# Sparse attention branch of a decoder layer: the high parts of six weight tiles made by ScalarE instead of GpSimd

## Chip, cores and metric

The kernel runs as one program on the 8 cores of one Trainium2 chip. Its time is the device time of the slowest core, in microseconds. All times below are of one profiled execution unless a median of runs is named.

## The reference, cut to what matters

One layer of a decoder over 1024 tokens of width 1024: `x += W_o( sum_m sigmoid(g_m(h)) * P_m(mixer_m(h)) )` with `h = RMSNorm(x)`, then `x += W_down(relu(W_up(RMSNorm(x)))**2)`. There are three mixers: gated linear attention, stick-breaking attention and a sparse attention. The sparse one has a compressed, a selected and a window branch:

```python
s = einsum(q, k_cmp) * scale + bias;  p = masked_softmax(s)          # compressed, 63 blocks
o_cmp = p @ v_cmp;  imp = p.sum(heads) summed over each selection block
_, sel = lax.top_k(score(imp), 8)                                    # 8 of 16 blocks of 64 keys
o_slc = softmax(q @ k[sel] + bias) @ v[sel];  o_win = softmax(q @ k[last 512] + bias) @ v
o = g0 * o_cmp + g1 * o_slc + g2 * o_win
```

All in float32. `proj = h @ w_in[l]` feeds all mixers; its columns "sv" are the values of the stick-breaking attention.

## The kernel before

**Split products.** Each large product is made of three matmuls in the chip's reduced format: every weight tile of 128 x 1024 (a "slot") is loaded into a `stage` buffer and split into a high part `wh` and a low part `wl = stage - wh`; the activations are split once into `hH` and `hL`. A product unit (`product_unit`, matmuls at line 302) multiplies `wh` by `hH`, `wh` by `hL` and `wl` by `hH`, for two blocks of the contraction, six matmuls to one bank of PSUM. The last unit of a slot signals `w_used`. `high(eng, s)` (line 265 on GpSimd, 267 on ScalarE, in both cases after waiting for the load and for `w_used` of the slot that had this pair of buffers before) makes the high part; `low(eng, s)` (line 279) waits for `w_high` and makes the low part; `product_unit` waits for `w_low`. `load` on SyncE waits for the low part of the slot that had the stage buffer before. Until the last value slot there are three pairs of buffers, so a slot's high part can be made once the slot three places ahead of it is used up.

**The stage around the change.** `sparse_attention` runs 19 steps. A unit of attention is "cmp" (all heads, step 0), "win" or "slc" of one head; they come in the order cmp, win 0, win 1, slc 0, slc 1, win 2, win 3, slc 2, slc 3, and so on. In step s TensorE makes the scores of unit s (lines 1572 to 1580), turns the probabilities of unit s-1 in two parts (`turn`, lines 1598 and 1602; the `pen` of the block choice at line 1594, in step 3), multiplies unit s-2 with its values (1610, 1619) and turns the result back (1625). Between these stand product units in an order written out by hand (`FILL`, `steps`): four units in steps 0 and 1, two in step 2, five in step 3, two in each later one. They compute first the remaining values, products SV[0] and SV[1], four slots each. The first two of these eight slots are split ahead of the stage; the other six are called value slots 1 to 6 here. TensorE first needs value slot 1 in step 2, slot 2 in step 3, slot 3 in step 4, slot 4 in step 6, slot 5 in step 8 and slot 6 in step 10.

**ScalarE** in step s: `taken` of the first part of unit s-1 (copy of the turned probabilities, line 1719 or 1724, which signals `t_out`), the exponentials of unit s (line 1750 or 1755), the first of `highs[s]`, `taken` of the second part, then values' high parts, finished products and the other `highs`. **VectorE** in step s: in step 1 the normalisation of the compressed probabilities (1816 to 1822); the sum of scores and bias with its row maximum (`front`, 1799, 1803); in step 2 the copy of the compressed output (1861) and the block choice (`choose`, lines 1828 to 1838, a chain in which each instruction waits for the one before); `factor` (1810, 1812); the sum of the output (1855); the low parts of the turned probabilities (`turn_low`, 1843); adding up (1866). TensorE's turn of `pen` waits for `choose` and for both `turn_low` of unit 1, the second of which stands behind `choose` on VectorE. **GpSimd** runs one list: for each of the value slots its high and its low part, then the low parts of later slots, whose high parts are ScalarE's. **SyncE** issues loads of later slots in `load`'s order, between loads of the bias tables.

Of the kernel before, what the change touches and what calls it, by code (L numbers as in the profile page):

```python
# [73 lines left out]
def with_dim(ap, axis, count):  # L74

    dims = [list(d) for d in ap.ap]
    dims.insert(axis, [0, count])
    return bass.AP(ap.tensor, ap.offset, dims)


def build(nc, x, w, out):
    ctx = ExitStack()
    with ctx:
# [147 lines left out]
        def staged(x_):  # L231

            return run(x_).rearrange("p (k n) -> p k n", k=2)
# [18 lines left out]
        def high(eng, s):  # L252

            if s >= len(slots) or slots[s].g.whole:
                return
            x_ = slots[s]
            n = x_.g.ncols
            eng.wait_ge(w_loaded[x_.stage], x_.loaded)
            if x_.part_before is not None:
                eng.wait_ge(w_used, x_.part_before + 1)  # L260
            elif x_.part >= PAIRS[0]:
                eng.wait_ge(w_used, late)
            src, dst = staged(x_), WH[x_.part][:, :, 0:n]
            if eng is nc.gpsimd:
                ins = eng.tensor_tensor(dst, src, with_dim(with_dim(one[:, 0], 1, 2), 2, n), ALU.mult)  # L265
            elif eng is nc.scalar:
                ins = eng.copy(dst, src)  # L267
            else:
                ins = eng.tensor_copy(dst, src)
            ins.then_inc(w_high[x_.part], 1)  # L270

        def low(eng, s):

            if s >= len(slots) or slots[s].g.whole:
                return
            x_ = slots[s]
            n = x_.g.ncols
            eng.wait_ge(w_high[x_.part], x_.split)
            eng.tensor_tensor(WL[x_.part][:, :, 0:n], staged(x_),  # L279
                              WH[x_.part][:, :, 0:n].bitcast(F32), ALU.subtract).then_inc(w_low[x_.part], 1)  # L280
# [92 lines left out]
        SPLITS_AHEAD = {"kv": 1, "gla": 2, "nsa": 5, "sb": 6, "ffn": 0}  # L373
# [14 lines left out]
        late = len(slots)  # L388
# [22 lines left out]
        def block_slots(name, before, ahead):  # L411

            start = block_end[before] + ahead[before] if before else 0
            return range(start, block_end[name] + ahead[name])
# [1034 lines left out]
        def sparse_attention(block, output_low, queries_low):  # L1449
# [32 lines left out]
            for u, (kind, h) in enumerate(units):  # L1482
                for n, (_, a, m) in enumerate(pieces[first_piece[u]:first_piece[u + 1]] if kind != "cmp" else [(0, 0, 4), (0, 4, 4)]):
                    turn_of[u, n] = len(turns)
                    turns.append((u, a, m))
                if u == 1:
                    turn_of["pen"] = len(turns)
                    turns.append(("pen", 0, 0))
            last_turn = {u: turn_of[u, 1] for u in range(N)}
            split_turns = [n for n, (u, _, _) in enumerate(turns) if u != "pen" and units[u][0] != "cmp"]  # L1490
            lows_until = [sum(m < n for m in split_turns) for n in range(len(turns) + 1)]

# [11 lines left out]
            steps, highs = [[] for _ in range(N + 2)], [[] for _ in range(N + 2)]  # L1504
# [13 lines left out]
                highs[last_values + n * (N + 2 - last_values) // len(split_here[2:])].append(s_)  # L1518
            highs[N].append(highs[N + 1].pop(0))
            by_vector = highs[N] + highs[N + 1]  # L1520
            lows_here = {N + 1: by_vector}
            ends = [[(g, i) for g, j, i in st if j == g.nslots - 1 and g is not EARLY[1]] for st in steps]

            @block.sync
            def _(sp):
                todo = list(block_slots("nsa", "gla", LOADS_AHEAD))

                def slots_in(n):
                    for s in todo[:n]:
                        load(sp, s)  # L1530
                    del todo[:n]

                slots_in(4)
                for h in range(2, NH):
                    sp.wait_ge(added, first_piece[LAST_TABLE_USE[h - 2] + 1])
                    load_table(sp, table[h % 2], h, t_in[h % 2])
                    if h % 2:
                        slots_in((0, 3, 1, len(todo))[h // 2])

            @block.gpsimd  # L1540
            def _(pool):
                pool.wait_ge(ex_in, 16)
                for s in block_slots("nsa", "gla", SPLITS_AHEAD):
                    if s < late:
                        high(pool, s)
                    if s not in by_vector:
                        low(pool, s)

            @block.tensor
            def _(pe):  # L1550
                pe.wait_ge(ex_in, 16)

                def scores(u):
                    kind, h = units[u]
                    for n in range(first_piece[u], first_piece[u + 1]):
                        _, a, m = pieces[n]
                        b = bank[SCORES[n % 2]]
                        if n >= 2:
                            pe.wait_ge(added, n - 1)
                        if kind == "cmp":  # L1560
                            pe.wait_ge(output_low, 1)
                            pe.wait_ge(queries_low, 2)
                            pe.matmul(b[:, :], identb[:, :], with_dim(cmpmaskb[:, :], 1, NH), start=True, stop=True)
                            for h in range(NH):
                                dst = b[:, h * 64:(h + 1) * 64]
                                pe.matmul(dst, qS[:, h, :], kcH[:, :], start=False, stop=True, skip_group_check=True)
                                last = pe.matmul(dst, qS[:, h, :], kcL[:, :], start=False, stop=True, skip_group_check=True)
                            last.then_inc(scores_full, 1)
                            continue
                        br = 1 if kind == "win" else 0  # L1570
                        dst, cols = b[:, 0:m * P], slice(a * P, (a + m) * P)
                        pe.matmul(dst, qS[:, h, :], kH[br][:, cols], start=True, stop=False)  # L1572
                        if kind == "slc":
                            if n == first_piece[u]:
                                pe.wait_ge(qp_ok, 1 + h // (NH // 2))
                            last = pe.matmul(dst, qP[:, h % (NH // 2), :], kL[0][0:64 + NSEL, cols], start=False, stop=True)  # L1576
                        else:
                            last = pe.matmul(dst, qS[:, h, :], kL[1][:, cols], start=False, stop=a != 0)
                        if kind == "win" and a == 0:
                            last = pe.matmul(dst, identb[:, :], windowb[:, :], start=False, stop=True)  # L1580
                        last.then_inc(scores_full, 1)
# [806 lines left out]
        with nc.Block() as block:  # L2388
            project_keys_values_decays(block)
            used, output_low, queries_low = gla_and_compression(block)  # L2390
            give_back(used)
            sparse = sparse_attention(block, output_low, queries_low)
            stick = stick_breaking(block, *sparse)
            merge_and_mlp(block, *stick)
# [84 lines left out]
```

## Time and profile before

| | us |
|---|---|
| median of 3 runs (lowest, highest) | 515.62 (515.59, 517.38) |
| the profiled execution, its own time | 514.79 |
| its span, first to last instruction (core 7, the slowest) | 513.0 |
| spans of the other cores | 510.6 to 512.1 |
| TensorE busy (share) | 501.9 (98%) |
| GpSimd busy, of it high parts x15 and low parts x28 | 98.3, 28.8 and 67.5 |

"PE" is TensorE's matmuls, "PEld" its weight loads, DVE is VectorE, ACT ScalarE, POOL GpSimd. A row of the timeline has start, duration, engine, line, operation, output<-input with shape, and in brackets the idle time before it with what ended it. A row of waits has the waiting engine and line, whom it waited for, the total, the number of times and the longest. A row of windows has the stretch, its length, busy time of each engine with the number of instructions, the granted TensorE clock (1.00 is 2.4 GHz, 0.50 would be 1.2 GHz), the DMA share and GB/s. A step of the sparse stage is 5 to 6 us long after step 3; the stage begins at about 230 us on core 7.

### The profile page before, as it was taken

What the parts mean: (1) busy time and instruction counts of PE and PEld (TensorE: products, weight loads), DVE (VectorE), ACT (ScalarE), POOL (GpSimd) and SP (SyncE); (2) the same over time, 40 slices, a digit from 0 to 9 for tenths busy, and PEclk for the clock granted to TensorE, in tenths of its full rate; (3) what the DMA queues carried; (4) which work ended last, traced back from release to release, by engine and by line L of the source; (5) the groups of instructions that cost most, each with busy time, mean ns of one, the idle gap of its engine ahead of it and who ended that gap; (6) DMA issues with size and microseconds to landing.
All of it is one profiled execution on the core that took longest, in us unless ns stands there. A gap on an engine that the chain in (4) does not pass through costs nothing.

```text
span 513.0 us, 6915 instructions; the slowest of 8 cores (510.6 to 513.0 us)
## 1 busy us (share of the span) xinstructions
PE 501.9 (98%) x2553; PEld 411.3 (80%) x2553; DVE 370.9 (72%) x509; ACT 315.6 (62%) x454; POOL 98.3 (19%) x52
## 2 busy tenths in 40 slices
PE   8999999979999999999999999998999999999997
PEld 5998876867888888778888888887987677888885
DVE  3976799777433703837777786769898889998993
ACT  3946896768310232431354458797998669988880
POOL 1000000000003636655543118930000000000000
PEclk9999999989999999999999999999999999999999
DMA  8960746795624221252052219959989999999931
GB/s 240 320 241 1 213 156 209 208 276 178 214 85 106 74 83 42 87 165 67 16 167 80 84 41 231 353 176 302 333 276 309 348 341 333 344 330 336 327 129 41
DMA packets 30461, 100.88 MB, mean 197 GB/s; under 512 B 5643, under 2 KB 5899, under 8 KB 30428
## 3 DMA queue, kind: packets, MB, share of 16 engines
q1 hardware_dynamic: 30428, 100.45, 61.3%
q8 instruction: 20, 0.33, 0.3%
q14 instruction: 13, 0.11, 0.1%
HBM read 98.79 MB, written 0.60 MB: 194 GB/s over the span
## 4 chain that ended last, share of the span: by engine, by line
PE 81%; DVE 7%; ACT 5%; DMA 3%; issue 2%; SPq 0%; ACTq 0%; DVEq 0%
PE bank L302 61%; PE bank L1602 2%; PE bank L1619 2%; DVE wl L279 2%; ACT wh L267 2%; DMA xt<-xt 2%; DMA w<-nsa_wk 2%; PE bank L318 1%; PE bank L1572 1%; PE bank L1202 1%; PE bank L642 1%; PE bank L1576 1%; PE bank L644 1%; PE bank L1909 1%; PE bank L1991 1%
## 5 line engine op out<-in xcount | busy, mean ns | idle before, releaser
L279 DVE TENSOR_TENSOR wl<-stage,wh 128x1024 fp32r<-128x1024 f32 (+1 forms) x127 | 149.6, 1216 | 30.5 <-ACT wh L267 30.0
L267 ACT CAST wh<-stage 128x1024 fp32r<-128x1024 f32 (+1 forms) x140 | 141.8, 1044 | 37.2 <-PE bank L302 37.1
L302 PE MATMUL bank<-wh,hH 128*128 128x512 f32 (+2 forms) x272 | 106.3, 391 | 0.8 <-DVE hL L942 0.4
L302 PE MATMUL bank<-wh,hL 128*128 128x512 f32 (+2 forms) x272 | 103.1, 379 | 0.0
L302 PE MATMUL bank<-wl,hH 128*128 128x512 f32 (+2 forms) x272 | 102.7, 378 | 0.0
L279 POOL TENSOR_TENSOR wl<-stage,wh 128x1024 fp32r<-128x1024 f32 x28 | 67.5, 2423 | 29.0 <-ACT wh L267 27.8
L265 POOL TENSOR_TENSOR wh<-stage,one 128x1024 fp32r<-128x1024 f32 x15 | 28.8, 1917 | 209.4 <-PE bank L302 209.4
L302 PEld LDWEIGHTS bank<-wh,hH 128*128 128x128 f32 x272 | 51.7, 190 | 12.8 <-DVE wl L279 2.6
L302 PEld LDWEIGHTS bank<-wl,hH 128*128 128x128 f32 x272 | 51.5, 189 | 8.9
L302 PEld LDWEIGHTS bank<-wh,hL 128*128 128x128 f32 x272 | 51.6, 190 | 6.6 <-issue 0.2
L302 PE MATMUL bank<-hH,wh 128*128 128x512 f32 x128 | 51.5, 402 | 0.4 <-DVE wl L279 0.4
L302 PE MATMUL bank<-hH,wl 128*128 128x512 f32 x128 | 50.0, 391 | 0.0
L302 PE MATMUL bank<-hL,wh 128*128 128x512 f32 x128 | 50.0, 390 | 0.0
L1724 ACT CAST pT<-bank 128x512 fp32r<-128x512 f32 (+1 forms) x32 | 16.2, 507 | 38.0 <-PE bank L1602 37.9
L302 PEld LDWEIGHTS bank<-hH,wh 128*128 128x128 f32 x128 | 24.0, 188 | 6.0 <-DVE wl L279 0.9
L302 PEld LDWEIGHTS bank<-hH,wl 128*128 128x128 f32 x128 | 24.0, 188 | 5.2
L302 PEld LDWEIGHTS bank<-hL,wh 128*128 128x128 f32 x128 | 24.1, 188 | 4.5
L302 PE MATMUL bank<-wh,h2H 128*128 128x512 f32 x64 | 26.0, 406 | 0.1
L302 PE MATMUL bank<-wl,h2H 128*128 128x512 f32 x64 | 25.1, 392 | 0.0
L302 PE MATMUL bank<-wh,uH 128*128 128x512 f32 x64 | 25.0, 391 | 0.0
L302 PE MATMUL bank<-wh,h2L 128*128 128x512 f32 x64 | 25.0, 390 | 0.0
L302 PE MATMUL bank<-wl,uH 128*128 128x512 f32 x64 | 24.9, 389 | 0.0
(334 smaller groups left out, 869.4 us busy)
## 6 DMA issues: line engine op xcount, KB each, us to landing
stage<-w_up SPq DMA_DIRECT2D x32, 512.0 KB, 17.9
stage<-w_down SPq DMA_DIRECT2D x32, 512.0 KB, 18.6
stage<-w_mg SPq DMA_DIRECT2D x24, 512.0 KB, 7.5
stage<-w_gv SPq DMA_DIRECT2D x8, 512.0 KB, 8.5
stage<-w_gk SPq DMA_DIRECT2D x8, 512.0 KB, 5.6
stage<-w_sk SPq DMA_DIRECT2D x8, 512.0 KB, 3.5
stage<-w_sv SPq DMA_DIRECT2D x8, 512.0 KB, 3.4
table<-bias_rev SPq DMA_DIRECT2D x8, 512.0 KB, 4.9
```

The lines of the kernel that those rows point to most:

```text
L265: ins = eng.tensor_tensor(dst, src, with_dim(with_dim(one[:, 0], 1, 2), 2, n), ALU.mult)
L267: ins = eng.copy(dst, src)
L279: eng.tensor_tensor(WL[x_.part][:, :, 0:n], staged(x_), WH[x_.part][:, :, 0:n].bitcast(F32), ALU.subtract).then_inc(w_low[x_.part], 1)
L302: last = pe.matmul(dst, lhs, rhs, start=(j == 0 and n == 0), stop=(j == g.nslots - 1 and n == 5))
L318: last = pe.matmul(bank[b][:, :], x32[:, 2 * j + kk, :], staged(x_)[:, kk, :], start=(j == 0 and kk == 0), stop=(j == g.nslots - 1 and kk ...
L642: pe.matmul(bank[7][:, cols], blkS[i][:, 4 * c + m, :], w1H[n % 2][:, m, :], start=(c == 0 and m == 0), stop=(c == CHUNKS - 1 and m == 3))
L644: last = pe.matmul(bank[7][0:64, cols], blkS[i][:, 4 * c + m, 0:64], w1L[n % 2][:, m, :], start=False, stop=(c == CHUNKS - 1 and m == 3), ...
L1202: last = pe.matmul(bank[7][:, hs], ktok[t % 2][:, hs], gv[:, t, hs], start=False, stop=True, skip_group_check=True)
L1572: pe.matmul(dst, qS[:, h, :], kH[br][:, cols], start=True, stop=False)
L1602: last = pe.transpose(b[:, i * P:(i + 1) * P], sB[u % 2][:, (a + i) * P:(a + i + 1) * P], const("ident"))
L1619: last = pe.matmul(bank[OUT][:, 0:2 * P], kvR[:, t0 + a + i, c0:c0 + 2 * ND], pT[n][:, i, :, :].rearrange("p e c -> p (e c)"), start=(a + ...
L1724: act.copy(pT[half][:, 0:m, 0, :], src).then_inc(t_out, 1)
```

## The change

`value_slots` are the six value slots in order. They are added to `highs` of steps 0, 1, 2, 4, 5 and 7, so that ScalarE makes their high parts, each behind the exponentials of its step and ahead of the second `taken`. GpSimd's list holds only low parts.

```diff
             highs[N].append(highs[N + 1].pop(0))
             by_vector = highs[N] + highs[N + 1]
+            value_slots = [s_ for s_ in block_slots("nsa", "gla", SPLITS_AHEAD) if s_ < late]
+            for s_, at_step in zip(value_slots, (0, 1, 2, 4, 5, 7)):
+                highs[at_step].append(s_)
             lows_here = {N + 1: by_vector}
...
                 pool.wait_ge(ex_in, 16)
                 for s in block_slots("nsa", "gla", SPLITS_AHEAD):
-                    if s < late:
-                        high(pool, s)
                     if s not in by_vector:
                         low(pool, s)
```

## Rows read from the trace of the kernel before

**Rows 1.** The page, part 1: busy time, share and instructions of each engine.
```profile
PE 501.9 (98%) x2553; PEld 411.3 (80%) x2553; DVE 370.9 (72%) x509; ACT 315.6 (62%) x454; POOL 98.3 (19%) x52
```

**Rows 2.** Windows of the sparse stage: PE, PEld, DVE, ACT, POOL, clock, DMA.
```profile
230.00:260.00 30.00, 29.89 (x162) 24.41 (x161) 22.66 (x40) 9.16 (x19) 17.09 (x8) 1.00 0.15 53
260.00:300.00 40.00, 39.79 (x231) 32.54 (x231) 29.59 (x66) 19.17 (x37) 11.79 (x6) 1.00 0.31 93
```

**Rows 3.** Waits of TensorE in the whole span, the two longest.
```profile
PE bank L642 <- DVE w1L L1065: 2.6, 1, 2.6
PE bank L1974 <- DVE sspL L2085: 1.9, 2, 1.4
```

**Rows 4.** Timeline of weight loads at the turn of pen.
```profile
252.45 0.19 PEld L302 LDWEIGHTS bank<-wl,hH 128*128 128x128 f32 x1
253.14 0.09 PEld L1594 LDWEIGHTS bank<-cst,pen 128*16 128x16 f32 x1 [0.50 <-issue]
```

**Rows 5.** Timeline of VectorE around the block choice, steps 1 and 2.
```profile
248.67 0.69 DVE L1861 COPY acc<-bank 128x512 f32<-128x512 f32 x1 [0.62 <-PE bank L1610]
...
249.54 0.17 DVE L1829 TENSOR_TENSOR bscore<-bscore,cst 128x16 f32<-128x16 f32 x1
...
252.78 0.29 DVE L1843 TENSOR_TENSOR pT<-bank,pT 128x128 fp32r<-128x128 f32 x1
```

**Rows 6.** Timeline of GpSimd, high parts (L265) and low parts (L279).
```profile
216.28 2.45 POOL L279 TENSOR_TENSOR wl<-stage,wh 128x1024 fp32r<-128x1024 f32 x1
...
238.87 2.72 POOL L279 TENSOR_TENSOR wl<-stage,wh 128x1024 fp32r<-128x1024 f32 x1
243.27 1.89 POOL L265 TENSOR_TENSOR wh<-stage,one 128x1024 fp32r<-128x1024 f32 x1 [1.68 <-PE bank L302]
245.24 2.50 POOL L279 TENSOR_TENSOR wl<-stage,wh 128x1024 fp32r<-128x1024 f32 x1
```

**Rows 7.** Timeline of VectorE at the same times as rows 6.
```profile
216.50 2.31 DVE L1436 TENSOR_TENSOR kcL<-kcraw,kcH 64x64 fp32r<-64x64 f32 x1
218.84 0.22 DVE L1437 TENSOR_TENSOR kcL<-kcraw,kcH 64x64 fp32r<-64x64 f32 x1
...
240.48 1.66 DVE L1822 TENSOR_TENSOR sB<-sB,grev 128x504 f32<-128x504 f32 x1
...
247.36 0.69 DVE L1843 TENSOR_TENSOR pT<-bank,pT 128x512 fp32r<-128x512 f32 x1
```

**Rows 8.** Timeline of ScalarE, steps 1, 2, 7 and 8.
```profile
244.92 0.58 ACT L1719 COPY cmpT<-bank 63x512 f32<-63x512 f32 x1
246.74 0.59 ACT L1724 CAST pT<-bank 128x512 fp32r<-128x512 f32 x1 [1.25 <-PE bank L1602]
247.32 0.83 ACT L1755 ACTIVATE sB<-sB,small 128x640 f32<-128x640 f32 x1
...
281.75 0.27 ACT L1724 CAST pT<-bank 128x128 fp32r<-128x128 f32 x1
...
286.84 1.03 ACT L267 CAST wh<-stage 128x1024 fp32r<-128x1024 f32 x1
```

**Rows 9.** Timeline of TensorE's turns in steps 2 and 8.
```profile
246.11 0.60 PE L1602 MATMUL bank<-cst,sB 128*128 128x128 f32 x4
...
286.89 0.63 PE L1602 MATMUL bank<-cst,sB 128*128 128x128 f32 x4 [0.21 <-issue]
```

**Rows 10.** Timeline of VectorE, end of step 7 and step 8.
```profile
282.12 0.28 DVE L1843 TENSOR_TENSOR pT<-bank,pT 128x128 fp32r<-128x128 f32 x1
282.55 1.29 DVE L1799 TENSOR_TENSOR sB<-bank,table 128x512 f32<-128x512 f32 x2
...
285.76 0.42 DVE L1855 TENSOR_REDUCE oT<-bank 128x128 f32<-128x256 f32 x1 [0.35 <-DVE small L1812]
```

**Rows 11.** Windows at TensorE's longest wait, core 7 and then core 0.
```profile
104.00:112.00 8.00, 6.50 (x26) 5.54 (x27) 7.61 (x15) 6.43 (x9) 0.00 (x0) 0.79 0.88 270
...
102.00:110.00 8.00, 5.54 (x28) 4.42 (x27) 6.45 (x11) 7.29 (x9) 0.00 (x0) 1.00 0.93 294
```

## The prediction

> **What bounds the kernel now.** I read the busy times first: TensorE is busy 501.9 of 513.0 us and GpSimd only 98.3 [rows 1]. Then the windows of the stage that the change touches: TensorE works 29.89 of 30 us and 39.79 of 40 us there, at a granted clock of 1.00, while ScalarE works 9.16 and 19.17 us [rows 2]. The reader sees two things: no engine but TensorE can be the bound here, and a faster split can give back at most the 0.3 us that TensorE is idle. So the question is not what the six high parts cost, but whether anything that TensorE waits for comes later. The list of TensorE's waits has one in this stage, the 0.21 us ahead of the turn at 286.89 [rows 9]. The timeline shows another that the list does not name: the weight load for the turn of `pen` starts at 253.14, where the rhythm of 0.23 us from the load at 252.45 would have put it near 252.9 [rows 4]. What ends this wait is VectorE: the last `turn_low` of unit 1 ends at 252.78 + 0.29 = 253.07, 0.07 us ahead of the load [rows 5]. The chain on VectorE from the copy of the compressed output (248.67) over `choose` to this `turn_low` therefore has no slack at all: every tenth that it loses, TensorE loses.
>
> **What is removed.** Six high parts on GpSimd of 1.89 us, as that at 243.27 [rows 6] make 11.3 us on an engine that is idle four fifths of the time. Value slot 3, for one, has its low part at 245.24 + 2.50 = 247.74 and is not needed before step 4. Nothing of it is on TensorE's path: 0 from that side.
>
> **What is added.** Six copies on ScalarE of 1.03 us, as the one at 286.84 [rows 8]. ScalarE has the room (9.16 busy of 30), but each copy stands ahead of the second `taken` of its step, for which TensorE may wait. Both waits inside a copy (the load, the last use of its pair) are met when ScalarE gets there: in step 2, for instance, the pair of slot 3 was free at 243.27, when GpSimd took it [rows 6]. I go through the steps.
>
> Step 0: the copy follows the exponentials of the compressed scores and holds back only two copies of values that VectorE takes after 243 us. 0.
>
> Step 1: the second `taken`, at 244.92 [rows 8], now starts 0.94 us later (two successive instructions of ScalarE overlap by 0.1 us), at 245.86, and ends at 246.44. TensorE's next turn started at 246.11 without a wait [rows 9] and needs it; with 0.1 us for signal and weight load it starts at 246.54. Cost 0.43 us at this point. Behind it on TensorE stand the product of the compressed probabilities with its values and, through that, VectorE's copy at line 1861, which shifts from 248.67 to 249.10.
>
> Step 2 is the one that counts. The first `taken` shifts from 246.74 to 247.17, the exponentials from 247.32 to 247.66 (they no longer wait for VectorE's maximum, only for that `taken`), their sum is read out by 248.59, and the copy of slot 3 runs from 248.49 to 249.53. GpSimd's low part of slot 3 follows 0.08 us later, at 249.61, and by the usual 2.40 us ends at 252.01. Before, the two instructions stood at 243.27 and 245.24 and were over by 247.74 [rows 6], ahead of `choose`; now the low part lies on it.
>
> What that does is to be read from the same trace. A subtraction of 64x64 elements, both inputs in SBUF, took 2.31 us at 216.50 and its like 0.22 us at 218.84 [rows 7]: it ended at 218.81, 0.08 us after the GpSimd instruction that had started at 216.28 and ended at 218.73 [rows 6]. The product at 240.48 took 1.66 us and ended at 242.14, 0.55 us after the low part of 238.87 + 2.72 = 241.59. VectorE's instruction with two SBUF inputs waits out the whole GpSimd instruction. One that takes an input from PSUM doesn't: `turn_low` at 247.36 took its usual 0.69 us [rows 7] though the low part ran until 247.74. The Trainium skill has this as a rule ("SBUF — State Buffer", section "Who interferes with whom"): VectorE with two SBUF inputs and GpSimd reading SBUF share a port, whoever issues first keeps it for the whole instruction. It speaks against this change; with the 115 ns that the page has elsewhere for resuming, the end of the wait would come some 0.05 us later than by my rows, which I leave out of the sum.
>
> `choose` consists of such instructions. With the copy at 249.10, its first, line 1829, comes up at 249.97 (0.87 behind the copy, as 249.54 was behind 248.67 [rows 5]) and finds GpSimd at work since 249.61. It ends at 252.01 + 0.05 = 252.06 instead of 249.71. The rest of the chain has nothing to wait for and keeps its length, 253.07 - 249.71 = 3.36 us, so that `turn_low` ends at 255.42 and the turn of `pen` shifts by 2.35 us. This takes in the 0.43 of step 1. If VectorE should come up before GpSimd (the margin is 0.36 us), the block falls on the second instruction and costs its full 2.40, so that the shift is 2.8; if GpSimd started 0.4 us earlier it would be 2.0. Bounds of this term: 0.4 (no block) and 2.8, value 2.35.
>
> Step 4: `taken` of the second part is 0.5 us later; VectorE's next wait for TensorE, 0.68 us long in those steps, swallows it. 0. Step 5: `taken` waits for TensorE until about when the copy ends. 0.
>
> Step 7: the copy of slot 6 moves the second `taken` from 281.75 to 282.57 [rows 8]. `turn_low` at 282.12 then starts at 282.86, and the sum of scores and bias at 283.06 instead of 282.55 [rows 10]. Of these 0.5 us the idle 0.35 in front of line 1855 takes a part; it starts at 285.95 instead of 285.76, and the turn at 286.89, which already waits 0.21 us for what follows [rows 9], shifts by 0.2 us. Bounds 0 and 0.5.
>
> **Loads.** SyncE's loads wait for the low parts, which end later: that of the slot that reuses slot 4's stage from 262 to some 271 us, that of slot 5's from 267 to 276. Both lie ahead of the next bias tables (278.65 before) and their tiles are split after 300 us; the DMA share here is 0.15 to 0.31 [rows 2]. 0.
>
> **Sum.** 2.35 + 0.2 = 2.55 us. TensorE is full behind the stage as well, with 1.9 us as its largest wait, for VectorE in the stick-breaking part [rows 3], and none for a load, so nothing gives it back. Against the profiled execution's own time: 514.79 + 2.55 = 517.3, span 515.5. The median of the runs shown is 0.83 us above that execution: 515.62 + 2.55 = 518.2. Own range of this case: 517.6 to 518.7.
>
> **Rivals.**
> Clock: TensorE would stand still for some 1.9 us at `pen`. On core 7 a wait of 2.6 us [rows 3] ended at 105.5, and the 8 us from 104 had a mean granted clock of 0.79 [rows 11]: 0.21 x 8 = 1.7 us lost. On core 0 it stayed at 1.00 around the same place, though TensorE was busy for only 5.54 of 8 us [rows 11]. If it falls on one core, 518.2 + 1.7 = 519.9. For it: eight cores, one is enough. Against: the stall is shorter.
>
> Miss: the low part of slot 3 doesn't meet `choose`, or a tiny instruction slips through. Then only 0.43 + 0.2 remain: 516.3. Against it: the row at 216.50 is as tiny, and the stretch of 249.5 to 252.4 is wide.
>
> Relief, the other side: without the high parts VectorE is free earlier in step 1 (the row maximum that releases the exponentials of step 2 comes 0.6 us sooner) and if this, not ScalarE's order, set the time of `choose`, both small stalls (0.27 at `pen`, 0.21 in step 8) would go: 515.62 - 0.5 = 515.1. It decides from the point where slot 3's low part ends ahead of 249.5, that is if ScalarE reached the copy by 246.0. Against it: the exponentials ahead of the copy began at 247.32 [rows 8].
>
> **How the numbers follow.** Forecast 64%, clock 14%, miss 12%, relief 7%, 3% for what I don't see. The range goes from the miss to the clock: 516.2 to 519.9. What a measurement can tell from no change is 0.5%, 2.6 us here, so the line is at 518.2 and cuts the forecast in two. Slower: 0.34 of the forecast, the clock's 0.14 and 0.01, together 0.49. Same: 0.30 + 0.12 + 0.07 and a rest, 0.49. Faster by so much: 0.02.
>
> **What would show it.** Line 1829 of 2 us or more in place of 0.17, ending with GpSimd's low part; the weight load at line 1594 with an idle of some 2 us ahead of it; the turn of step 2 0.4 us late; the turn of step 8 waiting 0.4 us; the high parts gone from line 265 but for nine. I am wrong if line 1829 keeps 0.17 us, or if TensorE makes up the delay behind the stage.

## The result and the profile after

The changed kernel takes 520.08 us (median of 4 runs, 519.97 to 521.16), the kernel before 515.61 us (515.36 to 517.38): a ratio of 1.0084, 95% interval 1.0067 to 1.0102. It is 4.5 us slower, where 2.55 us were forecast, and lies 0.2 us outside the range. The collision forecast at the block choice is there to the tenth of a microsecond. What I put at one chance in seven and left out of the sum, the fall of TensorE's clock, came as well. In some executions of several kernels here, the kernel before among them, the cores of one die ran at a lower clock for a long time; these executions are left out of every time and ratio below.

I read the page first, as before: the span, part 1, and of part 5 the group of GpSimd's high parts.

```profile
span 519.3 us, 6916 instructions; the slowest of 8 cores (514.4 to 519.3 us)
...
PE 503.4 (97%) x2553; PEld 412.0 (79%) x2553; DVE 371.3 (71%) x509; ACT 321.2 (62%) x460; POOL 86.1 (17%) x46
...
L265 POOL TENSOR_TENSOR wh<-stage,one 128x1024 fp32r<-128x1024 f32 x9 | 17.1, 1897 | 184.2 <-PE bank L302 184.2
```

Against [rows 1] six instructions have moved from GpSimd (98.3 to 86.1 us) to ScalarE (315.6 to 321.2), and nothing in the totals shows a loss of 4.5 us. It has to be looked for in the order of time. Two rows of core 6 of the kernel before, for the comparison that follows:

```profile
241.36 1.81 DVE L1848 TENSOR_TENSOR kvR<-kv,kvR 128x320 fp32r<-128x320 f32 x1
...
284.50 0.42 PEld L1602 LDWEIGHTS bank<-cst,sB 128*128 128x128 f32 x4 [0.60 <-issue]
```

The next rows are of core 6 of the changed kernel, where the clock never fell. Lines have moved by one: 1830 is 1829 of before, 1595 is 1594. First VectorE's timeline in step 1 and over the choice:

```profile
241.96 0.48 DVE L1849 TENSOR_TENSOR kvR<-kv,kvR 128x320 fp32r<-128x320 f32 x1
...
247.81 0.69 DVE L1862 COPY acc<-bank 128x512 f32<-128x512 f32 x1 [0.62 <-PE bank L1611]
...
248.67 2.06 DVE L1830 TENSOR_TENSOR bscore<-bscore,cst 128x16 f32<-128x16 f32 x1
250.77 0.43 DVE L1832 TENSOR_TENSOR gt<-bscore 128x256 f32<-128x256 f32 x1
...
253.80 0.29 DVE L1844 TENSOR_TENSOR pT<-bank,pT 128x128 fp32r<-128x128 f32 x1
```

GpSimd's timeline, the low parts of slots 2 and 3:

```profile
244.74 2.36 POOL L279 TENSOR_TENSOR wl<-stage,wh 128x1024 fp32r<-128x1024 f32 x1 [6.70 <-ACT wh L267]
248.30 2.40 POOL L279 TENSOR_TENSOR wl<-stage,wh 128x1024 fp32r<-128x1024 f32 x1 [1.21 <-ACT wh L267]
```

TensorE's weight loads at the turns of step 2, of `pen` and of step 8, the idle time ahead in brackets:

```profile
245.19 0.42 PEld L1603 LDWEIGHTS bank<-cst,sB 128*128 128x128 f32 x4 [0.63 <-ACT cmpT L1720]
...
254.16 0.09 PEld L1595 LDWEIGHTS bank<-cst,pen 128*16 128x16 f32 x1 [2.35 <-issue]
...
288.32 0.42 PEld L1603 LDWEIGHTS bank<-cst,sB 128*128 128x128 f32 x4 [1.02 <-issue]
```

The low part of the window values that had taken 1.81 us before, while GpSimd made a high part, takes 0.48 (line 1849), so VectorE is relieved there. Then the reader sees an instruction of 128x16 elements, 0.17 us before [rows 5], take 2.06 us: it came up at 248.67, which is 0.37 us after GpSimd had begun slot 3's low part at 248.30, and ended at 250.73, 0.03 us after that one's end at 250.70. The chain behind it kept its length, `turn_low` ended at 254.09, and the weight load for `pen` followed 0.07 us later with 2.35 us of idle ahead of it, where there was 0.50 before [rows 4]. The weight load for the turn of step 2 has 0.63 us of idle ahead of it, put down to ScalarE's `cmpT` (0.04 us before), and that of step 8 waits 1.02 us, 0.42 more than the 0.60 of the same core before. "issue" as a releaser only says that the profile shows nobody; at `pen` the end of `turn_low` 0.07 us ahead does.

The rest is in the clock. Windows of 2 us around `pen` on core 3, the slowest (columns as in [rows 2]), where the weight load for `pen` comes at 257.17:

```profile
255.00:257.00 2.00, 0.24 (x2) 0.00 (x0) 1.79 (x8) 0.00 (x0) 0.00 (x0) 1.00 0.00 0
257.00:259.00 2.00, 1.80 (x7) 1.52 (x8) 0.69 (x2) 0.57 (x1) 0.00 (x0) 0.79 0.03 8
259.00:261.00 2.00, 2.00 (x6) 1.51 (x6) 0.68 (x1) 0.00 (x0) 0.00 (x0) 0.50 0.00 0
261.00:263.00 2.00, 2.00 (x11) 1.72 (x10) 1.90 (x4) 0.00 (x0) 0.00 (x0) 0.86 0.18 31
```

TensorE stands still for most of 2 us; 1 us after it has begun again its clock goes to 0.50, 1.2 GHz (0.2 and 1.3 us after on the two other cores where it fell here), and a window of 2 us touches 6 matmuls, where the last one, nearly back at the full clock, touches 11. On core 0 the fall came at another place, ahead of `pen`, which is at 254.6 there:

```profile
244.00:246.00 2.00, 1.80 (x10) 1.20 (x10) 1.67 (x3) 1.62 (x4) 0.78 (x1) 1.00 0.00 0
246.00:248.00 2.00, 2.00 (x20) 1.83 (x17) 0.73 (x2) 1.63 (x4) 1.58 (x1) 1.00 0.04 8
248.00:250.00 2.00, 2.00 (x8) 1.57 (x8) 1.67 (x3) 0.71 (x1) 1.21 (x1) 0.69 0.66 209
250.00:252.00 2.00, 2.00 (x7) 1.49 (x6) 1.93 (x3) 0.27 (x1) 1.16 (x1) 0.50 0.13 53
```

There TensorE lost its time while `pen` was not ready anyway, and the fall cost nothing. That it also falls there, on cores 0, 1 and 5, was not in the prediction.

For all that follows I split the sparse stage on every core at three weight loads: that of the compressed scores (line 1563 before), that of `pen`, and the first of the last turn (line 1692). This table, worked out from their start times and from the granted clock between them, carries the comparison better than the run times do, because the slowest of eight cores also depends on where else a clock falls (core 7 of the kernel before lost 1.7 us near 105 [rows 11], and so do one to four of the eight cores in every trace here). A fall that begins while TensorE stands still at `pen` is counted as behind it.

| kernel | to `pen`, us | from `pen` to the end, us | clock fell ahead of `pen`, behind it |
|---|---|---|---|
| before | 22.9 | 87.8 to 87.9 | 0, 0 of 8 cores |
| changed | 25.2 | 88.2; 89.8 where it fell behind | 3, 3 |
| low_after_choice | 23.3; 24.4 to 24.5 where it fell | 88.2 to 88.5 | 3, 0 |
| slot3_alone | 25.9 | 87.8; 89.0 to 89.4 where it fell | 0, 6 |
| stall_filled | 25.2; 26.3 where it fell | 88.2 to 88.5 | 4, 0 |
| copies_behind | 22.9 | 88.3 | 0, 0 |
| alone_filled | 25.9 | 87.8 to 87.9 | 0, 0 |
| first_copy_behind | 24.7 to 24.8 | 88.2 to 88.3; 89.8 to 89.9 where it fell | 0, 3 |
| choice_left_alone | 22.4 to 22.5 | 88.2 to 88.3 | 0, 0 |
| before_delayed | 24.9 to 25.0 | 88.0 | 0, 0 |
| values_left_alone | 22.4 to 22.5 | 88.0 | 0, 0 |

Each fall in this stage is one stretch of 3.4 us at 1.2 GHz, which loses 1.7 us of clock.

The table does not hold the whole loss. From the start of TensorE's last matmul to the end of the span the changed kernel takes 3.9 us on every core and the kernel before 3.6 to 3.7, so 0.3 us are lost at the very end of the program. The same 0.3 us are there in stall_filled, copies_behind and first_copy_behind, and not in low_after_choice, slot3_alone, choice_left_alone or before_delayed. Its cause is open.

### The profile page after: what moved, and what is told of

The parts are those of the page before. It is cut to its first block, busy times and chain, and to the rows that moved or that the text cites. A ratio compares the mean times of both kernels' runs of the same rounds, so it can differ in the third digit from the quotient of the medians.

```text
span 519.3 us, 6916 instructions; the slowest of 8 cores (514.4 to 519.3 us)
## 1 busy us (share of the span) xinstructions
PE 503.4 (97%) x2553; PEld 412.0 (79%) x2553; DVE 371.3 (71%) x509; ACT 321.2 (62%) x460; POOL 86.1 (17%) x46
## 4 chain that ended last, share of the span: by engine, by line
PE 76%; DVE 9%; ACT 6%; DMA 5%; issue 2%; SPq 1%; ACTq 0%; DVEq 0%
PE bank L302 56%; DMA xt<-xt 4%; PE bank L1620 2%; PE bank L1603 2%; DVE wl L279 2%; ACT wh L267 2%; DMA w<-nsa_wk 1%; PE bank L318 1%; PE bank L1573 1%; PE bank L1202 1%; DVE xsum L956 1%; PE bank L1577 1%; PE bank L642 1%; PE bank L1910 1%; PE bank L1992 1%
## 5 line engine op out<-in xcount | busy, mean ns | idle before, releaser
L279 DVE TENSOR_TENSOR wl<-stage,wh 128x1024 fp32r<-128x1024 f32 (+1 forms) x127 | 149.6, 1216 | 30.6 <-ACT wh L267 30.1
L267 ACT CAST wh<-stage 128x1024 fp32r<-128x1024 f32 (+1 forms) x146 | 148.0, 1044 | 37.0 <-PE bank L302 36.8
L279 POOL TENSOR_TENSOR wl<-stage,wh 128x1024 fp32r<-128x1024 f32 x28 | 67.1, 2412 | 72.3 <-ACT wh L267 71.6
L265 POOL TENSOR_TENSOR wh<-stage,one 128x1024 fp32r<-128x1024 f32 x9 | 17.1, 1897 | 184.2 <-PE bank L302 184.2
L302 PE MATMUL bank<-wl,uH 128*128 128x512 f32 x64 | 24.9, 390 | 0.0
```

The lines of the kernel that those rows point to most:

```text
L279: eng.tensor_tensor(WL[x_.part][:, :, 0:n], staged(x_), WH[x_.part][:, :, 0:n].bitcast(F32), ALU.subtract).then_inc(w_low[x_.part], 1)
L302: last = pe.matmul(dst, lhs, rhs, start=(j == 0 and n == 0), stop=(j == g.nslots - 1 and n == 5))
```

## Experiments

Theory: GpSimd's low part of slot 3 blocks the choice on VectorE, TensorE stands still, and on some cores its clock falls. Rivals: ScalarE's added work costs the time in itself; the later order of loads does; the clock falls for a reason of its own. Each ratio is against executions of the kernel before that were taken beside that experiment, whose median was 514.6 to 514.9 us and not 515.6. So ratios can be compared with each other, and times only roughly.

**low_after_choice.** Only GpSimd's start of one instruction is moved.

```diff
                 for s in block_slots("nsa", "gla", SPLITS_AHEAD):
+                    if s == late - 4:
+                        pool.wait_ge(cmp_p_and_pen, 2)
                     if s not in by_vector:
                         low(pool, s)
```

> The changed kernel, but GpSimd starts the low part of value slot 3 only when the block choice on VectorE is done. All copies of ScalarE stay where the change put them. Theory (the low part blocks the chain of the choice, TensorE stands still for 1.9 us, and its clock then falls to 1.2 GHz for some 3.5 us): line 1830 takes 0.17 us again, what is left is the 0.43 us of step 1 and the 0.2 of step 8, no core loses clock in the sparse stage, 515.6 + 0.6 = 516.2 us. Rival (the six copies in ScalarE's order cost the time, whatever GpSimd does): near 520. Rival (the lock costs its 2 us, but the other 2 us have another source in the later load order): near 518.

516.53 us, ratio 1.0035 (1.0022 to 1.0048). Line 1832, which is 1830 of the changed kernel, takes its 0.17 us again (core 2):

```profile
248.57 0.17 DVE L1832 TENSOR_TENSOR bscore<-bscore,cst 128x16 f32<-128x16 f32 x1
```

The stall at `pen` and the falls behind it are gone, and with them more than half of the loss. ScalarE's six copies and the late loads are the same as in the changed kernel, so neither is the main cost. But I had expected no fall of the clock at all, and three cores have one ahead of `pen` which now costs them 1.1 us. The 0.4 us stall of step 2 is followed by 16 small matmuls of 64 columns (20 matmuls in the window 246 to 248 above), and then the clock falls. Whether the stall brings it was open until first_copy_behind. Of the stall, 0.4 us is what TensorE loses; only 0.2 us of it shows as idle time of the matmuls (1.80 busy of 2 us in the window from 244 above).

**slot3_alone.** The kernel before with one of the six moves; the edit is shown against the changed kernel.

```diff
-            for s_, at_step in zip(value_slots, (0, 1, 2, 4, 5, 7)):
-                highs[at_step].append(s_)
+            highs[2].append(value_slots[2])
...
+                    if s < late and s != late - 4:
+                        high(pool, s)
```

> The kernel before, with one of the six moves: the high part of value slot 3 by ScalarE in step 2; GpSimd makes the other five. Theory: the copy ends near 249.2 us on the scale of the profile before, the low part runs from 249.3 to 251.7 and line 1829 waits for it, so the turn of pen shifts by 251.7 - 249.7 = 2.0 us; the stall of 2.0 us brings the clock down on most cores for 1.7 us more: 515.6 + 3.7 = 519.3, and this single move is nearly the whole loss. Without the clock 517.6. Rival (the loss is spread over the six moves): about a sixth of 4.5, 516.4.

519.37 us, ratio 1.0087 (1.0074 to 1.0100): the one move alone loses as much as all six. That the two are equal is in part luck. `pen` came 3.0 us late, not the 2.0 expected, and 4.5 us were lost by the ratio, not 3.7. The timeline of core 3 shows where the third microsecond is (VectorE, then GpSimd):

```profile
247.05 2.05 DVE L1831 TENSOR_TENSOR bscore<-bscore,cst 128x16 f32<-128x16 f32 x1
...
251.42 1.29 DVE L1839 TENSOR_SCALAR pen<-pen 128x16 f32<-128x16 f32 x1
```

```profile
246.67 2.39 POOL L279 TENSOR_TENSOR wl<-stage,wh 128x1024 fp32r<-128x1024 f32 x1 [7.56 <-ACT wh L267]
250.74 1.94 POOL L265 TENSOR_TENSOR wh<-stage,one 128x1024 fp32r<-128x1024 f32 x1 [1.68 <-PE bank L302]
```

The first block pushed the chain onto GpSimd's high part of slot 4, which is still there in this kernel: it ends at 252.68, and line 1839, 0.17 us in the changed kernel, takes 1.29 us and ends at 252.71. A chain that is late meets what it had just missed. This second block costs 1.1 us, which the changed kernel doesn't have; in its place that one has the stalls of steps 2 and 8. On six cores the clock fell, and on four of them it was down up to 0.8 us before TensorE began again, so that less of the fall lay behind `pen` (89.0 to 89.4 us instead of 89.8).

**stall_filled.** The changed kernel with eight idle matmuls ahead of the wait.

```diff
                         for x_ in todo[:2]:
                             product_unit(pe, *x_, hH, hL)
+                        pe.wait_ge(o_out, 1)
+                        for _ in range(8):
+                            pe.matmul(bank[OUT][:, :], hH[:, 0, 0, :], hH[:, 0:4, 0, :], start=True, stop=True)
                         turn(turn_of["pen"])
```

> The changed kernel with eight idle matmuls of 512 columns (8 x 0.228 = 1.8 us, their result is overwritten unread) in TensorE's queue right ahead of its wait for pen. TensorE is busy while it waits; the chain on VectorE and the moment at which pen is ready stay. Theory (half of the loss is the clock that falls after the standstill): no core drops in the sparse stage, and the loss of the clock (0.11 x 15 = 1.65 us on six of eight cores) is gone: 515.6 + 2.6 = 518.2. Rival (the granted clock is not what costs the time, or falls for the power drawn and not for the standstill): 520, as the changed kernel.

518.44 us in the profiled execution, ratio 1.0072 (1.0054 to 1.0089), 0.6 us better than the changed kernel by the ratios, not 1.9, and the two intervals overlap. The falls behind `pen` are gone on all cores, as expected. Four cores fell ahead of `pen` instead, and since TensorE now had work up to `pen`, they paid 1.1 us for it (26.3 instead of 25.2). So filling one stall uncovered a fall that comes ahead of it. The question of the clock had to be put to a kernel without the stall of step 2.

**copies_behind.** The changed kernel with slot 3's copy in step 3, and the copies of steps 1 and 7 behind the second `taken`.

```diff
-            for s_, at_step in zip(value_slots, (0, 1, 2, 4, 5, 7)):
+            for s_, at_step in zip(value_slots, (0, 1, 3, 4, 5, 7)):
...
-                    for s_ in highs[s][:1]:
+                    for s_ in () if s in (1, 7) else highs[s][:1]:
                         high(act, s_)
                     if 1 <= s <= N:
                         taken(turn_of[s - 1, 1])
+                    for s_ in highs[s][:1] if s in (1, 7) else ():
+                        high(act, s_)
```

> The changed kernel with slot 3's copy in step 3 instead of step 2, and the copies of steps 1 and 7 behind the second taken of their step instead of ahead of it. All six high parts stay with ScalarE. Theory: nothing of the low parts meets the choice (slot 2's low part ends near 249, slot 3's starts near 259), the stalls of steps 1 and 8 are gone too, and what is left is the kernel before: 515.6 +- 0.3. A gain beyond that would need VectorE's relief of step 1 to reach TensorE, which by the first theory it does not. Rival (ScalarE's added work itself costs time): over 516.5.

515.81 us, ratio 1.0023 (1.0015 to 1.0032). All six high parts are with ScalarE and 0.0061 of the loss of 0.0084 is gone, so ScalarE's work is not the main cost, its places are. The forecast of no difference misses by 1.2 us. Two parts are visible. The stage is 0.4 us longer on every core: slot 3's copy now stands ahead of the second `taken` of step 3, and the weight load for the turn of the next step has 0.62 us of idle ahead of it where it had 0.35 (core 7 below). The end of the program is 0.3 us longer. The rest, about 0.5 us, is not explained.

```profile
263.59 0.42 PEld L1603 LDWEIGHTS bank<-cst,sB 128*128 128x128 f32 x4 [0.62 <-issue]
```

**alone_filled.** slot3_alone with 13 idle matmuls at the same place.

> The kernel with slot 3's move alone, and 13 idle matmuls (13 x 0.228 = 3.0 us) ahead of TensorE's wait for pen. In the trace of that kernel every core reaches pen 25.9 us after the stage's begin, and six of eight lose a further 1.2 to 1.6 us behind it at half clock (89.0 to 89.4 instead of 87.8 us from pen to the end of the stage). There was no stall ahead of pen that could bring the clock down earlier. Theory (the standstill brings the clock down): 25.9 again and 87.8 on all eight cores, and the time falls by the 1.5 us, from 1.0087 of before to 1.006. Rival (the clock falls for another reason, such as the load of the chip): 89 or more on most cores.

25.9 us to `pen` on every core, as without them, and 87.8 to 87.9 behind it on all eight. The same stretch of core 2 in slot3_alone and here:

```profile
253.00:255.00 2.00, 0.00 (x0) 0.00 (x0) 1.90 (x5) 0.00 (x0) 1.92 (x2) 1.00 0.00 0
255.00:257.00 2.00, 1.36 (x5) 1.15 (x6) 1.97 (x3) 0.57 (x1) 2.00 (x1) 0.74 0.00 0
257.00:259.00 2.00, 2.00 (x7) 1.51 (x6) 0.66 (x1) 0.00 (x0) 0.11 (x1) 0.50 0.00 0
```

```profile
253.00:255.00 2.00, 1.87 (x10) 1.26 (x9) 1.97 (x3) 0.57 (x1) 2.00 (x1) 1.00 0.00 0
255.00:257.00 2.00, 2.00 (x12) 1.71 (x11) 1.80 (x3) 0.00 (x0) 0.14 (x1) 1.00 0.00 0
257.00:259.00 2.00, 2.00 (x13) 1.68 (x12) 1.90 (x5) 0.44 (x1) 0.00 (x0) 1.00 0.18 16
```

`pen` is ready at the same time; only TensorE's idleness differs, and with it the clock. The same is seen without the traces. A core whose mean granted clock over the whole program is 0.997 or less has had at least one fall somewhere. In slot3_alone these are 33 of 40 cores of five executions, here 3 of 16 of two, and in the kernel before measured beside it 53 of 136. This shows the standstill as the cause of the fall at `pen`. The two executions took 518.01 and 518.20 us, against 518.64 to 519.42 of slot3_alone; they are too few for an interval, so for the time the gain of about 1 us is a hint only.

**first_copy_behind.** The changed kernel, only step 1's copy behind the second `taken` (as above, with `(1,)`).

> The changed kernel with one copy moved: that of step 1 behind the second taken. In the changed kernel the clock fell on six of eight cores, on three already around the 16 small matmuls behind the 0.4 us stall of step 2, hidden in the later wait for pen, and on three behind pen, where it cost 1.6 us. Theory (the small stall brings the early fall): no core loses clock ahead of pen; pen comes 24.9 us after the stage's begin on all cores (2.0 more than before, not 2.3); more cores than three fall behind pen, where they pay. About 518.5, no better than 0.5 us below the changed kernel although a stall is gone. Rival: the early falls stay, so they are not from the stall.

No core falls ahead of `pen`, as forecast, and `pen` comes after 24.8 us. Three cores fall behind it and pay 1.6 us; I had expected more than three. Ratio 1.0078 (1.0053 to 1.0104). Over all kernels here, those with the stall of step 2 (changed, low_after_choice, stall_filled) have early falls on 10 of 24 cores, the eight others on none of 64. So the stall brings the early fall. What the 16 small matmuls have to do with it, no run tests: they are in all these kernels, and without the stall nothing falls around them.

**before_delayed.** The kernel before with 11 idle matmuls at the place of stall_filled.

> The kernel before, with 11 idle matmuls (2.5 us) ahead of the wait for pen, of which the 0.27 us of waiting there swallow a part: TensorE is 2.24 us late and never idle. Asks whether a pure delay of TensorE in this stage comes through to the end. Theory (TensorE is the bound behind it too): the time grows by 2.2 us, 1.0043 of before, no fall of the clock. Rival (part of a delay is made up later, by loads that are already there): clearly less, 1.002 or below.

Ratio 1.0043 (1.0024 to 1.0062), the stage 2.2 us longer on every core, no fall. A delay of TensorE in this stage comes through whole.

**choice_left_alone.** low_after_choice with the copies of steps 1, 4 and 7 behind the second `taken`, and this on VectorE:

```diff
                         choose()
+                        turn_low(1, 1)
...
-                    if 2 <= s <= N:
+                    if 3 <= s <= N:
                         turn_low(s - 1, 1)
```

> All six copies stay with ScalarE: those of steps 1, 4 and 7 behind the second taken, slot 3's low part on GpSimd waits until the choice is done, and on VectorE turn_low of unit 1 comes ahead of the two instructions of factor behind the choice (0.45 us). Theory: pen 22.6 to 22.7 us after the stage's begin instead of 22.9, 87.8 us from there to the end, no fall of the clock in the stage: 0.2 us better than the kernel before, within its noise. Rival (VectorE's relief in step 1 gives TensorE more): over 0.5 us better. Rival (ScalarE's six copies cost even so): pen to end over 88.1.

515.55 us, ratio 1.0012 (1.0001 to 1.0024), where 0.2 us of gain was forecast. `pen` comes after 22.5 us, 0.1 to 0.2 us sooner than forecast, but 0.4 us is lost again behind it, so that the stage is as long as before; the 0.6 us of the ratio are not explained by it. GpSimd, released by the end of the choice, began its low part 0.5 us before VectorE came to its next instruction with two SBUF inputs, the low part of the values (0.68 us else). VectorE and GpSimd on core 7:

```profile
251.48 2.47 DVE L1853 TENSOR_TENSOR kvR<-kv,kvR 128x512 fp32r<-128x512 f32 x1
```

```profile
251.00 2.39 POOL L279 TENSOR_TENSOR wl<-stage,wh 128x1024 fp32r<-128x1024 f32 x1 [3.63 <-DVE pen L1843]
```

**values_left_alone.** One wait of it changed: `pool.wait_ge(added, first_piece[3] + 1)` instead of the one for the choice.

> The kernel choice_left_alone with one wait changed: GpSimd starts the low part of slot 3 not when the choice is done but when VectorE has taken the first piece of the scores of slc 0, so that it meets neither the choice nor the low part of the values (128x512, both inputs in SBUF), which took 2.47 us instead of 0.68 there and held TensorE for 0.24 us at the turn of step 3. Theory: pen after 22.5 us, then 87.8 to 87.9 to the end of the stage, 0.4 us better than the kernel before in the stage on every core; in the time 0.999, not to be told from 1. Rival (ScalarE's copies cost the 0.4 us behind pen): 88.2 stays.

22.4 to 22.5 and 88.0 us, 110.5 in sum against 110.7 before: 0.2 to 0.3 us better in the stage instead of 0.4. The 88.0 is that of before_delayed too, where TensorE doesn't wait at `pen` either, so 88.0 and not 87.8 seems to be what follows a turn without a wait. In the time nothing is to be seen: ratio 1.0012 (0.9996 to 1.0029). So the six moves, placed in this way, are worth nothing measurable, and I found no version that beats the kernel before.

## Why the prediction was wrong, point by point

- No gain from GpSimd's side: right. Even with the collisions of the choice and the values removed, the stage is only 0.2 to 0.3 us shorter.
- Step 1's copy delays the turn of step 2 by 0.43 us: right in size (`pen` at 23.3 in low_after_choice, 0.4 late). It had a second consequence that I did not see: on 3 of 8 cores the clock fell just behind the small matmuls that follow, which first_copy_behind ties to this stall.
- Slot 3's low part meets the choice and shifts `pen` by 2.35 us: right; 22.9 became 25.2. The times were 248.30 for GpSimd and 248.67 for line 1830, a margin of 0.37 us where 0.36 was worked out. The Trainium skill's rule ("SBUF — State Buffer", section "Who interferes with whom"), that whoever issues first keeps the shared port for the whole instruction, agrees with 2.06 us for an instruction of 0.17. Resuming took 0.03 us here (250.70 to 250.73), not the 115 ns that the prediction had set beside its rows.
- Step 8 0.2 us later: too small by half. It was 0.42. I let the idle 0.35 us ahead of line 1855 swallow 0.3 of the 0.5 us; on core 6 after, 0.24 of it remained. What that idle waits for I did not find.
- Loads cost 0: right. low_after_choice has loads as late, and where its clock didn't fall its stage is 0.8 us longer, which the two stalls of steps 2 and 8 account for.
- Nothing makes up the delay: right, as before_delayed shows. (The 1.9 us that the prediction calls TensorE's largest wait behind the stage is the sum of two, the longer 1.4 us [rows 3].)
- The clock: here the prediction failed. Its sum has nothing for a fall of the clock behind the standstill at `pen`, and the fall cost 1.6 us. The sum 2.55 + 1.7 = 4.2 us and the cause stand in the rival, but with a chance of 14%. Its argument against was "the stall is shorter" than the 2.6 us ahead of the one fall in the trace. That is one core of eight: the same trace has waits of 0.9 to 2.5 us at the same place on the other seven, without a fall there. With 1.9 us of standstill, 3 of the 5 cores that had not fallen already fell, with 3.1 us 6 of 8. The time is that of the slowest core, so that one in eight is enough, which the rival says and its chance does not reflect. Among eight cores that rival was the likely case, and the forecast should have been 519.9 with a range beyond it.
- Sum: 2.3 (`pen`) + 0.4 (step 8) + 1.6 (clock) = 4.3 us in the stage of a core that fell, and 0.3 us at the end of the program, against 4.5 measured. That the result lies only 0.2 us outside the range is owed to the clock's rival as its upper end; the range had no room for the 0.2 us more of step 8 and the 0.3 us of the end. In the profiled execution the slowest core, 3, had another 1.8 us from ahead of the stage (its stage began at 232.0, core 7's at 230.2 before), which no experiment here ties to the change.

## What to carry to other kernels

Taking work off an idle engine can cost more than leaving it there. Before a hand-off is retimed, list VectorE's instructions with two SBUF inputs (and its tensor_scalar, 1.29 us instead of 0.17 in slot3_alone) in the stretch where the remaining GpSimd work will land, above all chains of tiny ones: one of 0.17 us took 2.06 us here beside a GpSimd instruction of 2.40. And where TensorE will stand still for about 2 us, count the fall of the clock (1.6 us) into the forecast itself when the time is the slowest of eight cores.

## What the runs showed of the hardware that I had not expected

The clock fell not only at a standstill of 1.9 us or more (12 of 24 cores, in the changed kernel, first_copy_behind and slot3_alone), but also, on 10 of 24 (changed, low_after_choice, stall_filled), behind a delay of 0.4 us that was followed by 16 matmuls of 64 columns, through which TensorE counts as busy. Where a fall lies in time that TensorE waits anyway it costs nothing, so filling one stall can uncover the fall of another. Why only some of the cores fall with the same order of work stays open.
